# Decays and mask as one operand of 100 rows, and the last modulation row summed in the down projection

## The chip, the cores and the metric

The kernel runs on all 8 cores of one Trainium2 chip. Each core has its own instruction streams for TensorE (PE), VectorE (DVE), ScalarE (ACT), GpSimd (POOL) and SyncE (SP) and 16 DMA engines; the cores exchange nothing. The metric is the device time of the slowest core in microseconds (us). Before the change the median of three runs is 1102.58 us (1100.63, 1102.58 and 1103.93).

## The reference, cut to what matters

One layer of a hybrid trunk over 512 latent tokens and 256 context tokens of width 2048. A modulation (six vectors `mod` of 2048, from SiLU(c) times `w_ada`) scales, shifts and gates the two sub-layers:

```
y = token_mixer(modulate(x, mod, 0), modulate(xc, mod_c, 0), ...)
x = layer_norm(ALPHA * x + mod[..., 2, :] * y, ln1_g, ln1_b)
f = conv_ffn(modulate(x, mod, 3), ...)
x = layer_norm(ALPHA * x + mod[..., 5, :] * f, ln2_g, ln2_b)
```

The token mixer is latent attention (8 heads) beside a bidirectional mLSTM (4 heads). For token t, source s and a direction, the mLSTM weighs q(t).k(s) by exp(a(s) - m(t)). Here a(s) comes from the gates' running sums, m(t) is the running maximum, and latent sources on the wrong side of t are masked (-1e30). Each direction's sum is divided by max(|den|, exp(-m)). `mod[5]`, the last gate row, is wanted only behind the down projection of the MLP.

## The kernel before, in words

Each core computes 64 latent tokens and a neighbour on either side (NT = 66 rows). Everything that depends on all tokens is repeated on every core, and each core streams all weights. The order of the work on each engine is written out by hand; engines meet at semaphores only.

Stages, with their times in the profile: the first two modulation vectors and the early projections (0 to about 165 us); the remaining projections of the mixer (to 441); attention scores, softmax and context (to 496); the four mLSTM heads (496 to 543); attention values, turned weights and row sums (543 to 554); token sums and values, 16 steps (554 to 626); output projection, join and first layer norm (to 700); the MLP's gate and up products (to 960) and the down projection with the last norm (to 1106).

**Modulation beside the rest.** Rows 2 to 5 of the modulation are not TensorE work: VectorE multiplies tiles of 128x1024 weights by a scalar per partition and adds them up (`add_ada`, L1143), 8 parts of 16 tiles. GpSimd fetches the tiles. The last 32 tiles, the two halves of row 5, are the late ones (`add_ada_late`): 10 in the softmax, 8 behind it, and 4, 4, 4 and 2 in heads 0 to 3. Their four slots `late_w` are refilled as they are read. `sum_late` (L1651) then sums both accumulators over the partitions with TensorE: four fp32 products of 512 columns, which the trace shows as eight. `keep_mod_row5` (L1178) adds the bias on VectorE. It is wanted at `DOWN0 + 22`, where TensorE spreads it over the partitions.

**A head of the mLSTM** (`front(hd)`, L1799), in TensorE's order: queries (L1806), keys (L1762), own queries picked (L1815), `decays(hd, 0)` and `decays(hd, 1)`, scores (L1829); then the weights of the head before are turned (`turn_weights`, L1835). The decays put a(s), a row of one partition, on all 66 rows by a product with a selector. To keep precision the row is split in two fp32r parts, `arow_hi` and `arow_lo`, each on 4 partitions; the mask comes by a third product with an identity of 66 rows. Each direction is three parts of 256 columns with 2, 3 and 3 products:

```
nc.tensor.matmul(dst, who, arow_hi[:, d, cols], start=True, stop=False)
mm = nc.tensor.matmul(dst, who, arow_lo[:, d, cols], start=False, stop=(part == 0))
if part:
    mm = nc.tensor.matmul(dst, ident_r[:], mask_r[:, d, (part - 1) * half:part * half], start=False, stop=True)
```

ScalarE exponentiates each direction (L909). VectorE multiplies by the scores (L1322, two pieces), makes the denominators, adds both directions into `wsum`, takes the low part of the turned weights of the head before (`lo_weights`, L1313) and then adds its late tiles. So VectorE's next head can't begin before these are through.

**Behind head 3** TensorE runs the value products of attention (L1852, two halves b = 0 and 1 of four heads), turns the last weights, runs `sum_late`, waits for `w_lo_kept` (the low part of the last weights on VectorE) and starts the row sums (L1864, L1865) and the token sums (L1878 to L1880). VectorE has, in this order: the pieces of head 3, `lo_weights(2)`, two late tiles, `xn_lo(0)`, `lo_weights(3)`, `keep_mod_row5`, the low parts of the attention values, `xn_lo(1)`.

**SP's queue** issues, behind the last split projection unit: `wm`, the last bias row, the first gain and shift rows, `arow`, `wuv` (value weights), stream units 0 to 2, then, when 96 modulation tiles are done (the mask shares memory with a tile slot), the mask and the token tiles. The rest of the queue is the stream: 148 units of 1 MB in 9, later 10 slots, each asked for when `unit_done` says that its slot is free. The down projection is the last 44 units: `down_unit` reads a landed unit directly with fp32 products (L2011).

## Time and profile before

| | |
|---|---|
| median of three runs | 1102.58 us |
| the profiled execution's own time | 1107.65 us |
| its span on the slowest core (core 2) | 1106.1 us |
| spans of the 8 cores | 1083.9 to 1106.1 us |
| granted TensorE clock, mean of core 2 | 0.919 of 2.4 GHz |
| TensorE busy | 910.1 us, 82% |
| VectorE / ScalarE / GpSimd busy | 55% / 34% / 19% |
| moved by DMA | 315.74 MB, 285 GB/s over the span |
| chain that ended last | PE 48%, DMA 27%, DVE 11%, issue 5%, ACT 4% |

All times in the rows are microseconds from the start of the span of core 2. An fp32 product shows as two matmul records. An idle time in brackets is that of the engine just before the instruction, with what ended it. `PEclk` is the granted clock as a share of 2.4 GHz, so 0.50 is 1.2 GHz.

### The profile page before, as it was taken

How to read it: one execution, taken by the hardware profiler on the slowest of the kernel's cores; microseconds unless marked ns; L12 is line 12 of the kernel's file. 1: busy time of each engine (PE TensorE's matmuls, PEld its weight loads, DVE VectorE, ACT ScalarE, POOL GpSimd, SP SyncE). 2: the span in 40 equal slices, each digit the busy share in tenths (PEclk: the TensorE clock that was granted, in tenths of full speed). 3: DMA queues.
4: the chain of work that ended last, by engine and by line, in shares of the span. 5: the costliest groups of instructions: out<-in, count | busy, mean ns of one | idle time of the engine just before them, and what ended most of it. 6: DMA issues, size and time to landing. Idle time of an engine off the chain costs nothing.

```text
span 1106.1 us, 12605 instructions; the slowest of 8 cores (1083.9 to 1106.1 us)
## 1 busy us (share of the span) xinstructions
PE 910.1 (82%) x4292; PEld 569.5 (51%) x4292; DVE 610.7 (55%) x612; ACT 377.1 (34%) x401; POOL 208.4 (19%) x213
## 2 busy tenths in 40 slices
PE   3498995877999897879998897989799888876665
PEld 0265571654656876356587554655455555521211
DVE  0223235886457673576764686877987887500003
ACT  0222222431211211222232463677567766400000
POOL 0000011022112220021000000035855544410000
PEclk9898999888888788988899998899999999999998
DMA  8999969399799999677359899699999999999993
GB/s 271 327 330 330 334 213 313 97 299 311 232 289 303 307 286 294 222 223 232 115 168 295 258 321 321 224 335 346 339 332 341 323 334 345 336 337 344 339 339 115
DMA packets 60430, 315.74 MB, mean 285 GB/s; under 512 B 7225, under 2 KB 7873, under 8 KB 36031
## 3 DMA queue, kind: packets, MB, share of 16 engines
q1 hardware_dynamic: 41935, 247.81, 67.8%
q0 software_dynamic: 18432, 67.12, 19.5%
q8 instruction: 36, 0.59, 0.2%
q14 instruction: 27, 0.22, 0.1%
HBM read 314.28 MB, written 0.57 MB: 285 GB/s over the span
## 4 chain that ended last, share of the span: by engine, by line
PE 48%; DMA 27%; DVE 11%; issue 5%; ACT 4%; POOL 2%; SPq 1%; DVEq 0%; POOLq 0%; ACTq 0%
PE ps L1907 15%; DMA ring<-stream 12%; DMA wada<-ada 7%; DMA raw<-z_w 5%; DVE ring_lo L1378 4%; PE ps L1561 4%; PE ps L1526 3%; PE ps L1535 2%; ACT s_hi L946 2%; PE ps L1891 2%; DVE dve_acc L1143 2%; PE ps L1524 2%; PE ps L1560 2%; PE ps L1579 2%; DMA dve_w<-ada 2%
## 5 line engine op out<-in xcount | busy, mean ns | idle before, releaser
L1378 DVE TENSOR_TENSOR ring_lo<-ring,s_hi 128x2048 fp32r<-128x2048 f32 (+1 forms) x107 | 251.1, 2372 | 60.3 <-ACT s_hi L946 60.2
L946 ACT ACTIVATE s_hi<-ring 128x2048 fp32r<-128x2048 f32 (+1 forms) x107 | 197.7, 1862 | 74.6 <-PE ps L1907 62.9
L1907 PE MATMUL ps<-s_hi,x_st 128*128 128x512 f32 (+1 forms) x352 | 142.6, 411 | 31.4 <-DVE ring_lo L1378 31.2
L1907 PE MATMUL ps<-ring_lo,x_st 128*64 128x512 f32 (+1 forms) x352 | 137.4, 400 | 0.0
L1143 DVE SCALAR_TENSOR_TENSOR dve_acc<-dve_w,cT_s,dve_acc 128x1024 f32<-128x1024 f32 x90 | 115.2, 1280 | 28.5 <-DMA dve_w<-ada 23.9
L648 POOL DMA_DIRECT2D dve_w<-ada x96 | 51.4, 536 | 363.6 <-DVE dve_acc L1143 202.5
L2011 PE MATMUL ps<-ring,h_all 128*64 128x512 f32 x352 | 84.3, 601 | 38.3 <-DMA ring<-stream 37.2
L1049 DVE TENSOR_TENSOR w_lo<-raw,w_hi 128x1024 fp32r<-128x1024 f32 x22 | 26.9, 1224 | 156.1 <-ACT w_hi L731 156.1
L1907 PEld LDWEIGHTS ps<-s_hi,x_st 128*128 128x128 f32 (+1 forms) x352 | 58.2, 165 | 77.9 <-issue 50.9
L666 POOL TENSOR_TENSOR conv<-gT,vecs 128x256 f32<-128x256 f32 x11 | 24.4, 2215 | 282.5 <-ACT gT L993 282.5
L1424 DVE TENSOR_TENSOR down_sb<-ps,gate 128x512 f32<-128x512 f32 x2 | 1.4, 692 | 131.6 <-PE ps L2011 131.6
L2011 PEld LDWEIGHTS ps<-ring,h_all 128*64 128x64 f32 x352 | 24.8, 136 | 95.6 <-issue 95.4
L1535 PE MATMUL ps<-wada,cpad 128*32 128x512 f32 x256 | 41.8, 731 | 38.7 <-DMA wada<-ada 38.7
L731 ACT ACTIVATE w_hi<-raw 128x1024 fp32r<-128x1024 f32 x22 | 23.2, 1056 | 146.8 <-DMA raw<-z_w 146.8
L1907 PE MATMUL ps<-s_hi,x_lo 128*66 128x512 f32 x176 | 71.0, 404 | 0.0
L1907 PEld LDWEIGHTS ps<-ring_lo,x_st 128*64 128x64 f32 (+1 forms) x352 | 48.6, 138 | 24.7 <-issue 1.8
L1579 PE MATMUL ps<-raw,h_own 128*66 128x512 f32 x96 | 49.9, 656 | 8.1 <-DMA raw<-z_w 7.1
L1560 PE MATMUL ps<-hT_hi,w_hi 128*128 128x256 f32 x112 | 37.6, 335 | 16.4 <-DVE w_lo L1049 16.4
L1561 PE MATMUL ps<-hT_hi,w_hi 128*128 128x512 f32 x112 | 49.2, 440 | 0.0
L1561 PE MATMUL ps<-hT_lo,w_hi 128*128 128x512 f32 x112 | 49.2, 439 | 0.0
L1561 PE MATMUL ps<-hT_hi,w_lo 128*128 128x512 f32 x112 | 49.0, 437 | 0.0
L1143 DVE SCALAR_TENSOR_TENSOR dve_acc<-late_w,cT_s,dve_acc 128x1024 f32<-128x1024 f32 x30 | 38.4, 1281 | 7.3 <-DMA late_w<-ada 5.6
(281 smaller groups left out, 1622.6 us busy)
## 6 DMA issues: line engine op xcount, KB each, us to landing
ring<-stream SPq DMA_DIRECT2D x148, 1024.0 KB, 14.9
dve_w<-ada POOLq DMA_DIRECT2D x96, 512.0 KB, 7.9
wada<-ada SPq DMA_DIRECT2D x32, 1024.0 KB, 15.4
raw<-z_w SPq DMA_DIRECT2D x56, 512.0 KB, 7.9
late_w<-ada POOLq DMA_DIRECT2D x32, 512.0 KB, 5.5
wv<-w_v SPq DMA_DIRECT2D x16, 512.0 KB, 5.3
xT_s<-xT SPq DMA_DIRECT2D x4, 1536.0 KB, 18.3
xnat_s<-xnat SPq DMA_DIRECT2D x16, 384.0 KB, 8.7
```

Of the source, the lines that this page charges most:

```text
L648: pool.dma_start(dve_w[m % ADA_SLOTS][:], io["ada25"][i, k]).then_inc(dve_w_in[m % ADA_SLOTS], 16)
L946: nc.scalar.activation(s_hi[:, n % HI, cols], ring[SLOT_OF[n]][:, cols], ACT.Copy).then_inc(s_hi_ready, 1)
L1049: nc.vector.tensor_tensor(w_lo[:, s % 2, :], raw[:, n % RAWS, :], w_hi[:, s % 2, :].bitcast(F32), ALU.subtract).then_inc(lo_ready, 1)
L1143: nc.vector.scalar_tensor_tensor(acc[:], w[:], cT[:, k:k + 1], acc[:], ALU.mult, ALU.add)\
L1378: nc.vector.tensor_tensor(ring_lo[SLOT_OF[n]][:, cols], ring[SLOT_OF[n]][:, cols], s_hi[:, n % HI, cols].bitcast(F32), ALU.subtract).then_ ...
L1526: mm = nc.tensor.matmul(ps[:, 2 * p + i, :], lhs, hh[:, kt, CTX:TOK], start=first, stop=last)
L1535: mm = nc.tensor.matmul(ps[32 * k:32 * k + 32, 6, :], cpad[:, 4 * s + k, :], wada[:, s, k, :], start=(s == 0), stop=(s == 3))
L1560: nc.tensor.matmul(ps[:, 2 + x, 0:CTX], lhs, hh[:, kt, 0:CTX], start=first, stop=last)
L1561: mm = nc.tensor.matmul(ps[:, x, :], lhs, hh[:, kt, CTX:TOK], start=first, stop=last)
L1579: mm = nc.tensor.matmul(ps[0:NT, bank, :], h_own[:, flat(kt, NT)], raw[:, n % RAWS, e * 512:(e + 1) * 512], start=(kt == 0), stop=(kt == K ...
L1907: mm = nc.tensor.matmul(dst[0:rows, :], lhs, w[:, cols], start=first and p == 0, stop=last and p == len(stationary) - 1)
L2011: mm = nc.tensor.matmul(ps[r * OWN:(r + 1) * OWN, c, :], h_all[:, f, :], ring[SLOT_OF[n]][:, cols], start=(f == 0), stop=(f == FC - 1))
```

## The change

The two fp32r parts of the decays and the mask become one operand `decay_r` of 100 partitions: the mask on rows 0 to 65, the decays' high part on 66 to 69, zeros from 70 to 95 and the low part on 96 to 99. The selector gets the same 100 rows (identity, ones, zeros, ones), so that one product does what three did: each direction is one product of 256 columns and one of 512. The mask gains 256 zero columns for the context, and the operand lies in memory that is free earlier, so its loads are issued earlier in SP's queue; ScalarE rounds rows 0 to 95 in one copy. The copy of the identity goes.

`sum_late` moves behind unit 16 of the down projection, into another bank, and `keep_mod_row5` to the end of VectorE's stream work; the bias row is loaded at MLP unit 60. The turning of the last weights moves between the two halves of the attention values. The input arrays change with it (`sel` [4, 264] to [100, 264], `mask` [66, 2, 512] to [96, 2, 768]).

```diff
@@ -58,6 +58,8 @@
 TILES = [(a, min(a + 106, ROWS)) for a in range(0, ROWS, 106)]
+D_HI, D_LO = NT, 96
+D_ROWS = D_LO + 4
 HROWS = ML_HEADS * NT
@@ -308,25 +310,21 @@
     own = at("own_s", [P, LB, NT], 193.5)
-    mask = at("mask_s", [NT, 2, LAT], 194.5625)
     mod_row = [at("mod_row0", [4, 512], 203), at("mod_row1", [4, 512], 205)]
-    mod_row5 = at("mod_row5", [4, 512], 172)
-    bias5 = at("bias5", [4, 512], 28)
+    mod_row5 = at("mod_row5", [4, 512], 148)
     gain_rows = at("gain_rows", [4, 512], 30)
     xnat = at("xnat_s", [P, XN, TOK], 40)
-    arow = at("arow", [ML_HEADS, 2, TOK], 52)
-    arow_lo = at("arow_lo", [ML_HEADS, 2, TOK], 52, F32R)
-    arow_hi = at("arow_hi", [ML_HEADS, 2, TOK], 58, F32R)
-    mask_r = at("mask_r", [NT, 2, LAT], 194.5625, F32R)
-    sel_r = at("sel_r", [ML_HEADS, ML_HEADS * NT], 191.6875, F32R)
-    ident_r = at("ident_r", [NT, NT], 192.71875, F32R)
+    decay = at("decay", [D_ROWS, 2, TOK], 52)
+    decay_r = at("decay_r", [D_ROWS, 2, TOK], 52, F32R)
+    decay_top = at("decay_top", [D_ROWS, 2, TOK], 58, F32R)
+    sel_r = at("sel_r", [D_ROWS, ML_HEADS * NT], 191.6875, F32R)
     ones_r = at("ones_r", [P, P], 207.25, F32R)
@@ -575,17 +573,18 @@
             sp.dma_start(wm[:], io["w_m"]).then_inc(mem_in, 16)
-            sp.dma_start(bias5[:], io["bias25"][3]).then_inc(row_in, 16)
             for dst, row in [(gain_rows, 0), (shift_rows, 1)]:
                 sp.dma_start(dst[:], io["ln"][row].rearrange("(a m) -> a m", m=512)).then_inc(ln1_in, 16)
+            for rows in (slice(0, D_HI), slice(D_HI + 4, D_LO)):
+                sp.dma_start(decay[rows], io["mask"][rows]).then_inc(mask_in, 16)
             sp.wait_ge(arow_sent, 16)
-            sp.dma_start(arow[:], arow_d).then_inc(mem_in, 16)
+            for r in (D_HI, D_LO):
+                sp.dma_start(decay[r:r + 4], arow_d).then_inc(mask_in, 16)
             sp.dma_start(wuv[:], io["w_uv"]).then_inc(mem_in, 16)
             sp.wait_ge(dve_ada_done, IN_STREAM * KT)
-            sp.dma_start(mask[:], io["mask"]).then_inc(mask_in, 16)
             for k in range(XN):
@@ -617,10 +616,11 @@
                 if n == JOIN - 1:
-                    sp.wait_ge(row_ready, IN_STREAM + 2)
+                    sp.wait_ge(dve_ada_done, ADA_PARTS * KT)
                     sp.dma_start(gain_r[:], io["ln"][0].partition_broadcast(NT)).then_inc(ln1_in, 16)
                 if n == GATE0 + 60:
+                    sp.dma_start(mod_row5[:], io["bias25"][3]).then_inc(row_in, 16)
@@ -864,8 +864,8 @@
-            act.wait_ge(mem_in, 48)
-            nc.scalar.activation(arow_hi[:], arow[:], ACT.Copy).then_inc(decay_hi, 1)
+            act.wait_ge(mask_in, 64)
+            nc.scalar.activation(decay_top[D_LO:], decay[D_LO:], ACT.Copy).then_inc(decay_hi, 1)
@@ -887,8 +887,7 @@
-            act.wait_ge(mask_in, 16)
-            nc.scalar.activation(mask_r[:], mask[:], ACT.Copy).then_inc(mask_ready, 1)
+            nc.scalar.activation(decay_r[0:D_LO], decay[0:D_LO], ACT.Copy).then_inc(mask_ready, 1)
             for hd in range(ML_HEADS):
@@ -906,7 +905,7 @@
                     x = 6 * d
-                    nc.scalar.activation(expo[:, d, :], ps[0:NT, x:x + 2, :].rearrange("p a b -> p (a b)")[:, 0:TOK],
+                    nc.scalar.activation(expo[:, d, :], ps[0:NT, x:x + 2, :].rearrange("p a b -> p (a b)")[:, CTX:],
                                          ACT.Exp, bias=tok[:, 4 * d + hd:4 * d + hd + 1]).then_inc(decay_ready, 1)
@@ -1179,7 +1178,7 @@
                 dve.wait_ge(row_in, 64)
-                nc.vector.tensor_tensor(mod_row5[:], ps[0:4, 2, :], bias5[:], ALU.add).then_inc(row_ready, 1)
+                nc.vector.tensor_tensor(mod_row5[:], ps[0:4, 6, :], mod_row5[:], ALU.add).then_inc(row_ready, 1)
@@ -1297,7 +1295,8 @@
             dve.wait_ge(decay_hi, 1)
-            nc.vector.tensor_tensor(arow_lo[:], arow[:], arow_hi[:].bitcast(F32), ALU.subtract).then_inc(decay_lo, 1)
+            nc.vector.tensor_tensor(decay_r[D_LO:], decay[D_LO:], decay_top[D_LO:].bitcast(F32), ALU.subtract)\
+              .then_inc(decay_lo, 1)
             dve.wait_ge(p_turned, len(TILES))
@@ -1348,7 +1347,6 @@
             lo_weights(ML_HEADS - 1)
-            keep_mod_row5()
@@ -1487,6 +1485,7 @@
+            keep_mod_row5()
             dve.wait_ge(ln2_in, 32)
@@ -1651,8 +1650,8 @@
                 pe.wait_ge(dve_ada_done, KT * ADA_PARTS)
-                sum_rows(2, dve_acc[0], 0, True, False)
-                sum_rows(2, dve_acc[1], 1, False, True).then_inc(dve_summed, 1)
+                sum_rows(6, dve_acc[0], 0, True, False)
+                sum_rows(6, dve_acc[1], 1, False, True).then_inc(dve_summed, 1)
@@ -1751,7 +1750,7 @@
             def keys(hd):
-                pe.wait_ge(mem_in, 48)
+                pe.wait_ge(mem_in, 32)
                 if hd == 0:
@@ -1786,14 +1785,8 @@
             def decays(hd, d):
                 who = sel_r[:, hd * NT:(hd + 1) * NT]
-                half = LAT // 2
-                for part in range(3):
-                    cols = slice(part * CTX, (part + 1) * CTX)
-                    dst = ps[0:NT, 6 * d + part // 2, part % 2 * CTX:(part % 2 + 1) * CTX]
-                    nc.tensor.matmul(dst, who, arow_hi[:, d, cols], start=True, stop=False)
-                    mm = nc.tensor.matmul(dst, who, arow_lo[:, d, cols], start=False, stop=(part == 0))
-                    if part:
-                        mm = nc.tensor.matmul(dst, ident_r[:], mask_r[:, d, (part - 1) * half:part * half], start=False, stop=True)
+                nc.tensor.matmul(ps[0:NT, 6 * d, CTX:], who, decay_r[:, d, 0:CTX], start=True, stop=True)
+                mm = nc.tensor.matmul(ps[0:NT, 6 * d + 1, :], who, decay_r[:, d, CTX:], start=True, stop=True)
                 mm.then_inc(a_done, 1)
             def front(hd):
@@ -1843,7 +1836,7 @@
             pe.wait_ge(s_used, ML_HEADS)
-            pe.wait_ge(mem_in, 48)
+            pe.wait_ge(mem_in, 32)
             for b in range(2):
@@ -1852,10 +1845,10 @@
                 mm.then_inc(y_done, 1)
-            pe.wait_ge(w_lo_kept, ML_HEADS - 1)
-            turn_weights(ML_HEADS - 1)
-
-            sum_late()
+                if b == 0:
+                    pe.wait_ge(w_lo_kept, ML_HEADS - 1)
+                    turn_weights(ML_HEADS - 1)
+
             pe.wait_ge(w_lo_kept, ML_HEADS)
@@ -1867,9 +1860,7 @@
                 pe.wait_ge(xn_lo_ready, k + 1)
-                if k == 1:
-                    pe.wait_ge(row_ready, IN_STREAM + 1)
-                elif k >= 2:
+                if k >= 2:
                     pe.wait_ge(g_ready, k - 1)
@@ -2022,6 +2013,10 @@
                         turn_up(j - 1)
+                if n == DOWN0 + 16:
+
+                    pe.wait_ge(upT_kept, CT)
+                    sum_late()
                 if n == DOWN0 + 22:
@@ -2119,9 +2114,10 @@
         swap[m + 16 if m % 32 < 16 else m - 16, m] = 1.0
-    sel = np.zeros((ML_HEADS, ML_HEADS, NT), np.float32)
+    sel = np.zeros((D_ROWS, ML_HEADS, NT), np.float32)
     for hd in range(ML_HEADS):
-        sel[hd, hd] = 1.0
+        sel[0:NT, hd] = np.eye(NT)
+        sel[D_HI + hd, hd] = sel[D_LO + hd, hd] = 1.0
     pick = np.zeros((P, 4, 4), np.float32)
@@ -2156,9 +2152,9 @@
     s = np.arange(LAT)
-    mask = np.zeros((NT, 2, LAT), np.float32)
-    mask[:, 0][s[None, :] > tokens[:, None]] = MASKED
-    mask[:, 1][s[None, :] < tokens[:, None]] = MASKED
+    mask = np.zeros((D_LO, 2, TOK), np.float32)
+    mask[0:NT, 0, CTX:][s[None, :] > tokens[:, None]] = MASKED
+    mask[0:NT, 1, CTX:][s[None, :] < tokens[:, None]] = MASKED
     valid = np.eye(NT, NP, dtype=np.float32)
```

## Rows read from the trace of the kernel before

**Rows 1.** Core 2: us; busy PE, PEld, DVE, ACT, POOL; PEclk; DMA share; GB/s.

```profile
430.00:483.00 53.00, 41.40 (x178) 22.39 (x178) 27.62 (x44) 15.36 (x32) 5.29 (x10) 0.91 0.74 227
...
496.00:543.00 47.00, 43.91 (x218) 29.61 (x218) 31.69 (x51) 15.95 (x24) 6.80 (x13) 0.85 0.70 212
543.00:554.00 11.00, 10.85 (x58) 7.85 (x59) 7.84 (x14) 1.17 (x3) 0.00 (x0) 0.84 0.00 0
...
700.00:960.00 260.00, 228.99 (x1023) 142.51 (x1021) 209.62 (x86) 181.40 (x138) 132.90 (x72) 0.99 0.98 332
...
960.00:1078.00 118.00, 81.37 (x344) 26.28 (x346) 0.22 (x1) 2.98 (x6) 4.53 (x7) 1.00 1.00 339
```

**Rows 2.** Timeline of TensorE, down projection (start, us, what, idle before).

```profile
1006.50 1.94 PE L2011 MATMUL ps<-ring,h_all 128*64 128x512 f32 x8 [0.95 <-DMA ring<-stream]
...
1026.60 1.98 PE L2031 MATMUL ps<-mod_row,spread_s 4*128 4x512 f32 x4
```

**Rows 3.** Timeline of VectorE: first piece of each head.

```profile
505.52 0.95 DVE L1322 SCALAR_TENSOR_TENSOR expo<-ps,expo 66x768 f32<-66x768 f32 x1 [5.41 <-PE ps L1829]
...
517.38 0.95 DVE L1322 SCALAR_TENSOR_TENSOR expo<-ps,expo 66x768 f32<-66x768 f32 x1 [1.84 <-PE ps L1829]
...
530.14 0.95 DVE L1322 SCALAR_TENSOR_TENSOR expo<-ps,expo 66x768 f32<-66x768 f32 x1 [2.20 <-PE ps L1829]
...
541.00 0.95 DVE L1322 SCALAR_TENSOR_TENSOR expo<-ps,expo 66x768 f32<-66x768 f32 x1 [0.30 <-PE ps L1829]
```

**Rows 4.** Timeline of TensorE: decay products, scores, row sums.

```profile
499.88 0.33 PE L1793 MATMUL ps<-arow_hi,sel_r 4*66 4x256 f32 x1
...
500.50 0.34 PE L1796 MATMUL ps<-mask_r,ident_r 66*66 66x256 f32 x1
500.77 0.33 PE L1793 MATMUL ps<-arow_hi,sel_r 4*66 4x256 f32 x1
...
502.82 2.59 PE L1829 MATMUL ps<-kT,qsel 128*66 128x512 f32 x4
...
539.44 1.45 PE L1829 MATMUL ps<-kT,qsel 128*66 128x512 f32 x4
...
552.46 0.39 PE L1864 MATMUL ps<-WT_hi,ones_r 128*128 128x264 f32 x1
...
554.03 0.29 PE L1878 MATMUL ps<-WT_hi,x_nat_hi 128*128 128x264 f32 x1
```

**Rows 5.** Busy time in short stretches of the heads (columns as rows 1).

```profile
503.00:505.40 2.40, 2.40 (x5) 1.01 (x4) 0.00 (x0) 0.90 (x1) 0.00 (x0) 0.50 1.05 338
...
513.20:517.80 4.60, 4.60 (x16) 2.41 (x15) 2.65 (x3) 1.46 (x2) 1.59 (x3) 0.50 0.99 276
...
526.90:529.80 2.90, 2.90 (x7) 1.22 (x6) 1.04 (x1) 0.90 (x1) 1.06 (x2) 0.50 0.81 253
```

**Rows 6.** DMA issues of 430 to 560 us, by line.

```profile
late_w<-ada POOLq DMA_DIRECT2D x29, 512.0 KB, 5.4
```

**Rows 7.** Timeline of TensorE behind head 3.

```profile
543.10 5.41 PE L1852 MATMUL ps<-ctxT,wuv 128*128 128x96 f32 x32 [1.83 <-DVE expo L1322]
...
548.94 3.59 PE L1636 MATMUL ps<-dve_acc,pick_s 128*4 128x512 f32 x8
```

**Rows 8.** Timeline of VectorE behind head 3.

```profile
545.65 0.56 DVE L1313 TENSOR_TENSOR WT_lo<-ps,WT_hi 128x396 fp32r<-128x396 f32 x1
...
549.58 0.57 DVE L1313 TENSOR_TENSOR WT_lo<-ps,WT_hi 128x396 fp32r<-128x396 f32 x1
```

**Rows 9.** Timeline of ScalarE ahead of head 0.

```profile
478.88 1.47 ACT L868 ACTIVATE arow_hi<-arow 4x1536 fp32r<-4x1536 f32 x1
...
498.13 0.60 ACT L896 ACTIVATE qnat<-ps 128x512 f32<-128x512 f32 x1 [1.32 <-PE ps L1806]
```

**Rows 10.** Timeline of SP's queue.

```profile
436.30 0.31 SPq L588 DMA_DIRECT2D mask_s<-mask  x1
```

**Rows 11.** The page's costliest groups: the first stage's weights.

```profile
L1535 PE MATMUL ps<-wada,cpad 128*32 128x512 f32 x256 | 41.8, 731 | 38.7 <-DMA wada<-ada 38.7
```

More of the change, by code:

```diff
@@ L237 @@
     "bias25": [4, 4, 512], "xT": [P, KT, TOK], "xnat": [KT, P, TOK], "z_w": [NU, P, 1024],
-    "kr_rot": [ROPE, 2 * LAT + ROPE], "b_gate": [ML_HEADS, 4], "sel": [ML_HEADS, ML_HEADS * NT], "pick": [P, 4, 4], "spread": [4, 2, P],
+    "kr_rot": [ROPE, 2 * LAT + ROPE], "b_gate": [ML_HEADS, 4], "sel": [D_ROWS, ML_HEADS * NT], "pick": [P, 4, 4], "spread": [4, 2, P],
     "w_uv": [P, KVK, HEADS * VD], "w_m": [P, 2, ML_HEADS, 2, P], "w_v": [KT, P, ML_INNER],
     "stream": [NW, P, D], "ln": [4, D], "fold": [P, NT + OWN],
-    "x_own": [NT, D], "xT_own": [P, KT, NT], "rot_own": [ROPE, 2, NT], "own": [P, LB, NT], "mask": [NT, 2, LAT],
+    "x_own": [NT, D], "xT_own": [P, KT, NT], "rot_own": [ROPE, 2, NT], "own": [P, LB, NT], "mask": [D_LO, 2, TOK],
     "valid": [NT, NP], "order": [NT, NT],
@@ L270, in build_program @@
     pick = at("pick_s", [P, 4, 4], 2.4375)
-    sel = at("sel_s", [ML_HEADS, ML_HEADS * NT], 2.5)
+    sel = at("sel_s", [D_ROWS, ML_HEADS * NT], 2.5)
     gbias = at("gbias", [ML_HEADS, 4], 3.5625)
@@ L1264, in _ @@
             nc.vector.tensor_copy(sel_r[:], sel[:])
-            nc.vector.tensor_copy(ident_r[:], ident[0:NT, 0:NT])
             nc.vector.tensor_copy(ones_r[:], ones[:])
@@ L2138, in shape_constants @@
     return {"ident": np.eye(P, dtype=np.float32), "kr_rot": np.concatenate([cos, sin, swap], axis=1),
-            "sel": sel.reshape(ML_HEADS, -1), "pick": pick, "spread": spread, "fold": fold, "order": order}
+            "sel": sel.reshape(D_ROWS, -1), "pick": pick, "spread": spread, "fold": fold, "order": order}
 def fold_quarters():
```

## The prediction

> **What bounds the kernel now.** I read the busy time by stage first [rows 1]. From 700 us on the transfers run 98 to 100% of the time at 332 to 339 GB/s, and in the down projection TensorE takes 1.94 us per unit and then waits for the next megabyte [rows 2]. So the end comes when the stream of 148 weight units has landed. The transfers are not the bound before that: their share is 0.74 from 430 to 483 us, 0.70 in the four mLSTM heads (496 to 543 us) and 0.00 from 543 to 554 us [rows 1]. The edited products lie in the last two. There a microsecond saved starts everything behind it a microsecond sooner, the requests for stream units too, since they wait for slots that TensorE frees.
>
> In the heads, two engines take turns. TensorE is busy for 43.91 of 47.00 us [rows 1]. VectorE does 10.02 us of work for head 0 (517.38 - 1.84 - 505.52), 10.56 for head 1 and 10.56 for head 2, and ahead of heads 1, 2 and 3 it waits 1.84, 2.20 and 0.30 us for the scores of L1829 [rows 3]. Four late modulation tiles are in each such piece. So TensorE sets the pace, but VectorE is close behind and becomes the next limit.
>
> **The decay products.** Head 0's two directions take 16 products of 256 columns from 499.88 to 502.82 us, 2.94 us for 4096 columns [rows 4]. The new ones have 2 x (256 + 512) = 1536 columns. Their nearest rows are the row sums, the same kind of product at 128 rows: 12 of 264 columns from 552.46 to 554.03 us, 0.131 us each, 0.50 ns per column [rows 4]. Hence 0.76 us, 2.2 us saved per head. Bounds: a mask product of 66 rows holds TensorE 0.27 us for 256 columns (500.50 to the next at 500.77), which gives 1.6 us and a saving of 1.3; no row streams faster than the row sums, so above 2.2 there is nothing. I take 2.2, since the mask product stands between operands of 4 and of 66 rows and the row sums, like the new ones, keep one height.
>
> **What of that reaches the end.** Head 0's scores come 2.2 us sooner and VectorE's first piece starts at 503.3 instead of 505.52. From there VectorE works through: 503.3 + 10.02 + 10.56 + 10.56 = 534.4 for the start of head 3, where it was 541.00. That is 6.5 us: 2.2, and the waits of 1.84, 2.20 and 0.30 that shrink to nothing. The remaining TensorE saving is lost to VectorE. TensorE can follow: 43.91 less 4 x 2.2 is 35.1 us of work in a stretch of 40.4. One more term is open. The granted clock stood at 0.50 (1.2 GHz) during head 0's scores, from 503.0 to 505.4, right behind the 3 us of decay products, and again in heads 1 and 2 [rows 5]; they took 2.59 us, and 1.45 in head 3 at 2.4 GHz [rows 4]. If the short decays leave the clock up, head 0 gives 1.1 us more, 7.6 in all. Between 6.5 and 7.6 I take 6.9.
>
> The late tiles of the next head must be there sooner: their slots are refilled as they are read, one head (10.5 us instead of about 12) ahead, against 5.4 us from issue to landing [rows 6]. No wait.
>
> **The late modulation sums and the turned weights.** After head 3, TensorE runs the value products of attention from 543.10 for 5.41 us, turns the weights (0.43 us, 548.51 to 548.94), runs the late sums (3.59 us from 548.94) and begins the row sums at 552.46 [rows 4, 7]. These need the low part of the last weights, which VectorE had at 549.58 + 0.57 = 550.15 [rows 8]. In the new order TensorE does half of the value products until 545.8, waits for the low part of head 2 until 545.65 + 0.56 = 546.2, turns the weights until 546.7 and ends the other half at 549.4. VectorE is unmoved there: two late tiles and the first input tile lie ahead of its 549.58. So the row sums start at 550.3, 2.2 us sooner; the other 1.4 us of the late sums becomes a wait for VectorE. On VectorE the addition of the last modulation row, which waited for the late sums, is gone too, and the low parts behind it move up by the same. Bounds: if the clock is low in the row sums, which had 3.59 us of dense products ahead of them, they cost 1.6 us more (gain 0.6); 2.4 at best.
>
> **The sums in their new place.** Unit 16 of the down projection starts at 1006.50 us. There TensorE idles 0.95 us ahead of its 1.94 [rows 2], and 81.37 us of work in 118 [rows 1] make 1.0 us of idle per unit, so 3.6 us of sums is caught up within four units. Behind them in its queue stand only the next units. A slot comes free 3.6 us late once, with nine more in the ring. VectorE has nothing to do there, and the row is wanted 20 us later, at 1026.60 [rows 2]. Cost 0; without the cover of the transfers 3.6 us. The new wait for the last turned up projection is for a copy that ScalarE makes two units into the down projection. The bias row is one 8 KB issue on SP at MLP unit 60, 0.3 us beside a queue that waits for slots. SP's wait ahead of the first gain rows now asks for the last late tile, which lies ahead of the 549.58 on VectorE, while the issue comes with stream unit 24. The wait dropped ahead of token sum 1 is for rows folded during the softmax, long met.
>
> **Loads and copies.** The mask load (66 rows of 4 KB, issued at 436.30) becomes one of 396 KB and one of 156 KB, and the decay rows two of 24 KB. This is 0.32 MB more, 1.0 us at 332 GB/s. SP issues two more, 0.3 us each, ahead of the value weights and three stream units. They are read first at 478.88 by ScalarE, over 40 us later [rows 9, 10], with the transfers at 0.74: 0, at most 1.0. ScalarE's mask copy grows from 1024 to 1536 elements, which took 1.47 us for the decay rows, so by about 0.5 us; it has 1.32 us of idle behind it [rows 9]: 0. The selector grows from 4 to 100 rows, 0.10 MB more, in the first stage, where TensorE waits 38.7 us for its weights [rows 11]: 0.3 us, between 0 and 0.6. The copy of the identity (under 0.2 us on VectorE) goes where VectorE is ahead: 0.
>
> **Sum.** 6.9 + 2.2 - 0.3 = 8.8 us. The profiled execution took 1107.65 us (span 1106.1 and 1.55 around it), 5.1 above the median of 1102.58; it would take 1098.9, and the median 1093.8.
>
> **Rivals.** (a) The joint product costs what the mask product does, 1.6 us per head. Then 1.3 is saved per head and TensorE stays the limit: 1.3 x 3 + 0.3 = 4.2, with 2.2 - 0.3 it is 6.1, 1096.5. For it: the 0.27 us spacing. Against it: products of 128 rows run at 0.13. 14%.
>
> (b) The gain is absorbed by the stream. Its transfers fill 378 us; if they ran 2% slower because all cores ask sooner and closer together, about 8 us would go: 1101.5. For it: the share of 0.98 to 1.00. Against it: units are requested on freed slots, and the bytes are the same. 12%.
>
> (c) Slower, by the clock. In the heads TensorE will wait for VectorE more often. Of its 43.91 us some 9.9 were at 1.2 GHz; at full clock it would be 39, less 8.8 is 30.1 us. All of it at 1.2 GHz would be 60.3 us, against 47.0 now: 13.3 us lost, with the 1.9 gained elsewhere 1114. It decides once more than 19 of the 30 us run low. For it: the idle grows from 3.1 to about 5 us. Against it: from 430 to 483 us TensorE was busy only 78% and had a clock of 0.91 [rows 1]. The Trainium skill, TensorE: Matmul & The Clock Gate (section "A second HAM failure mode: psum-queue depth-cycling"), says that short idle moments between groups of products can make the clock swing between its levels and cost throughput; by that rule the change would buy idle time and pay in clock, 1114 at worst, while by the row of 430 to 483 us it costs nothing. 6%.
>
> **Numbers.** My forecast has 68%, with its own range from 1091.5 to 1096. About 0.3%, 3.3 us, is what a measurement of this kernel can tell from no change. Faster by more than that: 68 + 14 = 82%. Within it: (b), 12%. Slower: 6%. The range runs from the largest gain (7.6 + 2.4, 1092.6) less the 2 us by which runs lie under their median, to (a) with row sums at the low clock (1098.1) plus 1.4: 1090.5 to 1099.5. It leaves (b) and (c) out, 18%.
>
> **What would show it.** In the new profile: decays under 0.9 us per head; VectorE pieces 10.0 to 10.6 us apart with waits under 0.3 us ahead of heads 1 to 3; head 3's start to row sums 9.3 us instead of 11.5; the late sums near unit 16 with TensorE again waiting for the stream within four units; 700 to 1078 us unchanged in length. Wrong would be: waits for scores still above 1 us (a), the stages up to 626 us shorter but a lower rate behind (b), or a clock under 0.7 from 496 to 535 us (c).

## The result and the profile after

The changed kernel takes 1094.58 us (median of six runs, 1090.78 to 1096.35); the kernel before took 1103.26 us beside it (six runs, 1100.63 to 1105.51). The ratio is 0.992 with a 95% interval of 0.9895 to 0.9943, so 8.7 us or 0.8% faster. The forecast was 1093.8, in a range of 1090.5 to 1099.5. Medians here count every run; some runs came out in a slower state of the chip, and the ratios leave those out, so a ratio need not be the quotient of the medians beside it.

The profiled execution took 1092.54 us; its slowest core is core 4. Two lines of its page, span and busy time:

```profile
span 1090.9 us, 12509 instructions; the slowest of 8 cores (1077.1 to 1090.9 us)
...
PE 885.3 (81%) x4244; PEld 552.3 (51%) x4244; DVE 611.4 (56%) x611; ACT 377.3 (35%) x401; POOL 207.1 (19%) x213
```

First the busy time by stage, core 4 (columns as in rows 1). The five stretches are the four heads, behind head 3 up to the second token sum, the token sums, MLP gate and up products, and the down projection:

```profile
489.00:527.00 38.00, 31.65 (x170) 22.39 (x170) 30.39 (x47) 16.27 (x25) 7.02 (x13) 0.91 0.76 250
...
527.00:541.60 14.60, 11.82 (x68) 11.63 (x68) 10.19 (x20) 3.87 (x8) 0.00 (x0) 0.65 0.09 33
541.60:610.00 68.40, 63.06 (x400) 52.43 (x401) 37.50 (x64) 20.95 (x31) 0.00 (x0) 0.98 0.80 258
684.00:944.00 260.00, 229.38 (x1027) 142.11 (x1025) 211.27 (x87) 182.67 (x139) 131.68 (x72) 0.99 0.98 330
944.00:1062.00 118.00, 83.99 (x348) 26.38 (x348) 0.87 (x2) 2.98 (x6) 4.51 (x7) 1.00 0.99 337
```

In the heads TensorE is no longer the busier engine by much: 31.65 us in 38.00 against VectorE's 30.39, where it was 43.91 in 47.00 against 31.69 [rows 1]. The two last stretches have the length and the rates of before. The middle is new: behind head 3 the granted clock is 0.65 on average.

TensorE in heads 0 and 2:

```profile
492.98 0.31 PE L1788 MATMUL ps<-decay_r,sel_r 100*66 100x256 f32 x1
493.13 0.39 PE L1789 MATMUL ps<-decay_r,sel_r 100*66 100x512 f32 x1
493.36 0.28 PE L1788 MATMUL ps<-decay_r,sel_r 100*66 100x256 f32 x1
493.48 0.39 PE L1789 MATMUL ps<-decay_r,sel_r 100*66 100x512 f32 x1
493.70 1.45 PE L1822 MATMUL ps<-kT,qsel 128*66 128x512 f32 x4
...
510.56 1.95 PE L1808 MATMUL ps<-own_s,qnat 128*128 128x66 f32 x8 [3.29 <-DVE WT_lo L1312]
512.26 0.46 PE L1788 MATMUL ps<-decay_r,sel_r 100*66 100x256 f32 x1
...
513.58 2.76 PE L1822 MATMUL ps<-kT,qsel 128*66 128x512 f32 x4
```

Four products take 0.72 us (493.70 - 492.98) where sixteen took 2.94 [rows 4], and head 0's scores now take 1.45 us, not 2.59. Head 2 shows something that the prediction did not have: TensorE waits 3.29 us for the low part of head 0's turned weights before it may pick head 2's own queries, and then works at half clock, so that the same scores take 2.76 us.

VectorE, first piece of each head:

```profile
495.27 0.95 DVE L1321 SCALAR_TENSOR_TENSOR expo<-ps,expo 66x768 f32<-66x768 f32 x1 [0.79 <-PE ps L1822]
...
505.21 0.95 DVE L1321 SCALAR_TENSOR_TENSOR expo<-ps,expo 66x768 f32<-66x768 f32 x1
...
516.46 0.95 DVE L1321 SCALAR_TENSOR_TENSOR expo<-ps,expo 66x768 f32<-66x768 f32 x1 [0.69 <-PE ps L1822]
...
526.93 0.95 DVE L1321 SCALAR_TENSOR_TENSOR expo<-ps,expo 66x768 f32<-66x768 f32 x1
```

The waits of 1.84, 2.20 and 0.30 us [rows 3] have become 0, 0.69 and 0. The heads follow each other in 9.94, 11.25 and 10.47 us.

Behind head 3, TensorE and then VectorE:

```profile
529.02 3.70 PE L1845 MATMUL ps<-ctxT,wuv 128*128 128x96 f32 x16 [3.66 <-DVE expo L1321]
532.51 0.87 PE L1828 MATMUL ps<-ident,wsum 66*128 66x66 f32 x6
533.17 3.67 PE L1845 MATMUL ps<-ctxT,wuv 128*128 128x96 f32 x16
536.55 0.57 PE L1857 MATMUL ps<-WT_hi,ones_r 128*128 128x264 f32 x1
```

```profile
535.50 0.56 DVE L1312 TENSOR_TENSOR WT_lo<-ps,WT_hi 128x396 fp32r<-128x396 f32 x1
```

The row sums come 9.6 us after head 3's first piece (536.55 - 526.93), against 11.5 before [rows 3, 4]. They follow the value products without a wait. VectorE was through at 536.06, so it was not VectorE but the values at half clock that set the time: 3.70 and 3.67 us for what took 5.41 in all [rows 7]. On cores 1 and 2 the first half took only 2.26 and 2.56 us, the second 3.67 as everywhere.

The late sums in the down projection:

```profile
992.24 1.94 PE L2002 MATMUL ps<-ring,h_all 128*64 128x512 f32 x8 [0.99 <-DMA ring<-stream]
994.10 3.60 PE L1635 MATMUL ps<-dve_acc,pick_s 128*4 128x512 f32 x8
997.63 5.74 PE L2002 MATMUL ps<-ring,h_all 128*64 128x512 f32 x24
1004.66 1.94 PE L2002 MATMUL ps<-ring,h_all 128*64 128x512 f32 x8 [1.29 <-DMA ring<-stream]
```

Three units run back to back behind the sums, and at the fourth TensorE waits for the stream again.

**One measure for all kernels.** One execution's span varies by more than the parts of this change: head 0 begins on average (eight cores) at 489.3 us in the profile before, at 484.8 after, and at 481 to 488 in the experiments, for reasons that lie ahead of the edited code. So I time each stage on each core from head 0's first query product and take the mean of the eight. In us:

| kernel | VectorE's first piece of heads 0, 1, 2, 3 | row sums | first token values |
|---|---|---|---|
| before | 9.29, 21.21, 33.34, 44.60 | 56.43 | 63.50 |
| after | 6.05, 15.98, 27.23, 37.71 | 47.30 | 54.68 |
| decays alone | 6.05, 15.99, 27.23, 37.71 | 49.61 | 56.69 |
| late sums and turn alone | 9.14, 21.09, 32.48, 44.71 | 54.29 | 62.07 |
| after, turn put back | 6.05, 15.99, 27.23, 37.71 | 47.49 | 55.09 |
| after, decays issued 4 times | 8.12, 18.05, 28.69, 39.33 | 48.82 | 56.36 |
| after, late sums 4 times | 6.05, 15.99, 27.23, 37.71 | 47.29 | 54.68 |
| after, own queries in another bank | 6.04, 15.98, 26.45, 36.92 | 46.57 | 54.25 |
| after, thin tiles in the heads | 6.04, 13.45, 22.91, 31.57 | 40.64 | 48.49 |
| after, attention values early | 6.05, 15.98, 27.04, 37.51 | 47.01 | 55.21 |
| tiles moved, own queries in another bank | 6.04, 13.35, 21.11, 28.84 | 38.16 | 45.76 |
| the same, attention values early | 6.05, 13.36, 21.10, 28.84 | 36.40 | 44.25 |
| after, once more | 6.28, 16.21, 27.17, 37.64 | 47.18 | 54.60 |

Up to the first token values the change gains 63.50 - 54.68 = 8.8 us, and the medians of whole runs differ by 8.7.

From the row sums to the last down product it is 536.7 us before and 538.6 after, and 532.9 to 535.2 in all the other kernels, those whose row sums come 9 to 11 us sooner than after's among them. The changed kernel's own two profiles differ by 3.5 us here (538.6 and 535.2), so this length is known to some 3 us only; within that, what is gained ahead isn't taken back by the stream.

### The profile page after: what moved, and what is told of

Same layout as the page of the kernel before. It is cut to its first block, busy times and chain, and to the rows that moved or that the text cites. A ratio compares the mean times of both kernels' runs of the same rounds, so it can differ in the third digit from the quotient of the medians.

```text
span 1090.9 us, 12509 instructions; the slowest of 8 cores (1077.1 to 1090.9 us)
## 1 busy us (share of the span) xinstructions
PE 885.3 (81%) x4244; PEld 552.3 (51%) x4244; DVE 611.4 (56%) x611; ACT 377.3 (35%) x401; POOL 207.1 (19%) x213
## 4 chain that ended last, share of the span: by engine, by line
PE 45%; DMA 29%; DVE 13%; issue 6%; ACT 4%; POOL 2%; SPq 1%; DVEq 0%; POOLq 0%; ACTq 0%
PE ps L1898 15%; DMA ring<-stream 12%; DMA wada<-ada 7%; DMA raw<-z_w 6%; DVE ring_lo L1376 4%; PE ps L1525 3%; DVE dve_acc L1142 3%; PE ps L1560 3%; PE ps L1534 2%; PE ps L1882 2%; ACT s_hi L945 2%; PE ps L1523 2%; DMA wv<-w_v 2%; PE ps L1578 2%; PE ps L1559 2%
## 5 line engine op out<-in xcount | busy, mean ns | idle before, releaser
L1578 PE MATMUL ps<-raw,h_own 128*66 128x512 f32 x96 | 46.2, 611 | 9.1 <-DMA raw<-z_w 7.2
L1560 PE MATMUL ps<-hT_hi,w_hi 128*128 128x512 f32 x112 | 46.5, 415 | 0.0
L1560 PE MATMUL ps<-hT_lo,w_hi 128*128 128x512 f32 x112 | 46.3, 413 | 0.0
L1560 PE MATMUL ps<-hT_hi,w_lo 128*128 128x512 f32 x112 | 46.1, 412 | 0.0
L1142 DVE SCALAR_TENSOR_TENSOR dve_acc<-late_w,cT_s,dve_acc 128x1024 f32<-128x1024 f32 x30 | 38.5, 1282 | 8.0 <-DMA late_w<-ada 6.0
```

The costliest lines, as they stand in the source:

```text
L1142: nc.vector.scalar_tensor_tensor(acc[:], w[:], cT[:, k:k + 1], acc[:], ALU.mult, ALU.add)\
L1560: mm = nc.tensor.matmul(ps[:, x, :], lhs, hh[:, kt, CTX:TOK], start=first, stop=last)
L1578: mm = nc.tensor.matmul(ps[0:NT, bank, :], h_own[:, flat(kt, NT)], raw[:, n % RAWS, e * 512:(e + 1) * 512], start=(kt == 0), stop=(kt == K ...
```

## The experiments

Times of whole runs are given with the kernel before on the same chip. Where only one or two runs stand behind a total, I draw on the table alone.

**1. The decays alone.** The change without its second half: late sums, last modulation row and turned weights stay where they were before.

```diff
+            pe.wait_ge(w_lo_kept, ML_HEADS - 1)
+            turn_weights(ML_HEADS - 1)
+            sum_late()
             pe.wait_ge(w_lo_kept, ML_HEADS)
...
-                if n == DOWN0 + 16:
-                    pe.wait_ge(upT_kept, CT)
-                    sum_late()
```

> The joint decay operand alone; late sums, turned weights and bias row as before the change. The stage from head 0's first query product to the first product of token sum 1 was 61.2 us before and is 52.4 with the whole change. Theory (decays set the start of head 3, the sums what lies behind it): head 3's VectorE piece at +37.7 as with the whole change, from there to the row sums 11.5 as before, so the stage takes 54.1 and the time is 1096.3. Rival (the late sums are hidden as soon as VectorE is the limit): stage 52.4 to 53, 1094.6. Rival (most of the gain is the sums'): head 3 at +43 or later, stage 59, 1101.

Measured: head 3 starts at 37.71, exactly as in the whole change, 6.9 us before the old kernel; row sums at 49.61. Total 1091.72 us against 1103.88, ratio 0.989 (0.9814 to 0.9971). All of the gain in the heads is that of the decays, and it does not hide the late sums: row sums come 11.9 us behind head 3, where 11.5 was expected.

**2. The late sums and the turn alone.** The kernel before, with these moved as in the change.

> Late sums, bias row and turned weights as in the change; decays and mask as before it. Theory: head 3's VectorE piece at +45.0 as before, row sums 9.6 behind it instead of 11.4, stage 59.4, time 1101.4. The clock dips of before (scores of heads 0 to 2 at 1.2 GHz, 2.6 us each) are all there. Rival (the dips came from the order of the work behind the heads): scores at 1.45 us.

Measured: head 3 at 44.71 as before, row sums at 54.29, 2.1 us sooner; first token values 1.4 sooner. In the other pair (decays alone against after) it is 2.3 and 2.0 us. Total 1099.3 against 1103.88, ratio 0.999 (0.9954 to 1.003), too wide to show 2 us. The two halves add: 6.9 and 2.1 to 2.3 make 9.0 to 9.2, and the whole change has its row sums 9.1 us sooner. Here too the values ran mostly at half clock and row sums came 9.6 us behind head 3. The low clock in the heads did not stay where it was before: head 2's scores took 1.45 us on two cores, and head 3's 2.77 on five.

**3. The turn put back behind both halves of the values.**

```diff
-                if b == 0:
-                    pe.wait_ge(w_lo_kept, ML_HEADS - 1)
-                    turn_weights(ML_HEADS - 1)
+            pe.wait_ge(w_lo_kept, ML_HEADS - 1)
+            turn_weights(ML_HEADS - 1)
```

> The whole change, but the last weights are turned behind both halves of the attention values, as before. Theory (the low part of the last weights on VectorE sets the row sums, and the turning feeds it): value products of 5.4 to 7.4 us from +39.7 end at +45.2 to +47.1, turning 0.5 to 0.9, ScalarE 0.7, VectorE 0.7, so row sums at +47.5 to +49.5 against +47.3: 0.2 to 2.2 later. Rival (TensorE's own queue sets them, the order is of no account): row sums within 0.2 of +47.3.

Measured: row sums at 47.49, so the new place of the turn is worth 0.2 us on average. That is a mean of two cases: on four cores they start at 47.1, 0.2 us sooner than in the change, and on the other four at 47.9. Core 0, of the first kind, TensorE:

```profile
521.78 0.54 PE L1828 MATMUL ps<-ident,wsum 66*128 66x66 f32 x6
523.84 0.36 PE L1856 MATMUL ps<-WT_hi,ones_r 128*128 128x264 f32 x1 [1.52 <-DVE WT_lo L1312]
```

On this core the values took 5.41 us in all, with the clock at 1.00 for their first 1.5 us and at 0.50 for the next three, though the wait ahead of them was the same 3.66 us as in the change. The row sums then wait for VectorE, as I had thought they would in the change itself. They start at 47.09 there. On the other four cores the values took about 6.2 us.

**4. Every decay product issued four times** (same result, about the 2.9 us per head of the kernel before). It asks whether the length of that stretch or the kind of its products brought the low clock in the scores.

```diff
+                for _ in range(4):
                     nc.tensor.matmul(ps[0:NT, 6 * d, CTX:], who, decay_r[:, d, 0:CTX], start=True, stop=True)
```

> The whole change with each decay product issued four times (same result): 16 products per head, 6144 columns, about 2.9 us of TensorE as before the change, but of 100 rows instead of 4 and 66. Theory A (the clock fell behind the old products because they used few rows): the clock stays at 2.4 GHz through head 0's scores, 1.45 us, and head 0's VectorE piece starts at +8.3. Theory B (the time of fp32r products alone lets it fall): scores 2.4 to 2.6 us at 1.2 GHz, piece at +9.4 as before. Both: from head 1 on VectorE's pieces stay 10 to 10.6 apart under A, 11.9 to 12.7 under B.

Measured, core 4: the sixteen products run from 492.46 to 495.26 at a granted clock of 1.00, and the scores behind them take 1.45 us, in all four heads on all eight cores.

```profile
492.46 0.31 PE L1789 MATMUL ps<-decay_r,sel_r 100*66 100x256 f32 x1
492.61 0.39 PE L1790 MATMUL ps<-decay_r,sel_r 100*66 100x512 f32 x1
...
495.03 0.39 PE L1790 MATMUL ps<-decay_r,sel_r 100*66 100x512 f32 x1
495.26 1.45 PE L1823 MATMUL ps<-kT,qsel 128*66 128x512 f32 x4
```

In the kernel before, 2.94 us of products of 4 and 66 rows were followed by scores of 2.59 us at 1.2 GHz [rows 4, 5]. 2.8 us of products of 100 rows are not. So it isn't the time that the decays take, and head 0 gets the clock's share on top: 1.1 us on core 2, 0.9 on average (its scores took 1.89 to 2.61 us on the eight cores of the kernel before). What it is in the old products is not separated: they have fewer rows, and their height changes from one to the next. Nor do they bring the low clock every time, for in head 3 the same sixteen were followed by scores of 1.45 us on five of eight cores [rows 4]. The extra 2.1 us per head move head 3 by only 1.6 us: in heads 1 to 3 they lie in TensorE's waits, and head 2's low clock is gone, its wait for the low part of the weights being down from 3.29 to 1.29 us (core 4).

**5. The late sums issued four times over.**

```diff
+                for _ in range(3):
+                    sum_rows(6, dve_acc[0], 0, True, False)
+                    sum_rows(6, dve_acc[1], 1, False, True)
```

> The changed kernel with the late modulation sums issued four times over behind unit 16 of the down projection (14.4 us of TensorE instead of 3.6; the same result). Theory A (in the new place they lie beside the weight stream, whose units leave about 1 us of idle each): nothing is lost, the down projection keeps its 118 us within 0.5, and TensorE waits for units again 12 to 16 units further on. Theory B (a late slot delays the stream): the down projection is 3 to 11 us longer.

Measured, core 4:

```profile
971.23 13.90 PE L1635 MATMUL ps<-dve_acc,pick_s 128*4 128x512 f32 x32
985.05 10.52 PE L2005 MATMUL ps<-ring,h_all 128*64 128x512 f32 x48
...
1006.49 1.94 PE L2005 MATMUL ps<-ring,h_all 128*64 128x512 f32 x8 [0.27 <-DMA ring<-stream]
```

Even 13.9 us of sums are caught up after some eleven units (the first wait comes 23 us behind the sums on average), and from the row sums to the last down product it is 532.9 us, not more than in any other kernel. So the new place costs nothing that can be seen, with room to spare.

**6. Own queries in another bank.** TensorE waited for the low part of the weights only because this product shared a PSUM bank with them.

```diff
-                if hd >= 2:
-                    pe.wait_ge(w_lo_kept, hd - 1)
...
-                    mm = nc.tensor.matmul(ps[:, 3, 416:416 + NT], ...
+                    mm = nc.tensor.matmul(ps[:, 2, 0:NT], ...
```

> The changed kernel, with one wait less: the product that picks the own queries goes into another PSUM bank, so that from head 2 on it no longer waits for the low part of the weights turned a head earlier (in the changed kernel TensorE waits 3.3 us there, then runs at 1.2 GHz, and VectorE waits 0.69 us for head 2's scores). Theory A (a TensorE wait of some 3 us, not the thin decay products, brings the low clock of head 2; VectorE paces the heads): the scores of all four heads take 1.45 us, VectorE's wait ahead of head 2 goes, head 3 starts 0.7 us sooner against head 0's first query product (37.0 instead of 37.7). Theory B (idle of TensorE in the heads makes the clock fall wherever it lies, since VectorE sets the pace): the wait only moves, scores of one head still take 2.6 us or more, head 3 starts at 37.4 to 38.

Measured, core 4, head 2:

```profile
506.46 1.00 PE L1806 MATMUL ps<-own_s,qnat 128*128 128x66 f32 x8
...
508.11 1.46 PE L1820 MATMUL ps<-kT,qsel 128*66 128x512 f32 x4
510.02 0.56 PE L1826 MATMUL ps<-ident,wsum 66*128 66x66 f32 x6 [0.45 <-DVE WT_lo L1312]
```

Without the wait of 3.29 us no head runs at half clock: scores of 1.45 to 1.48 us in all heads on all cores, head 3 at 36.92, 0.8 us sooner. The first theory holds. Taking the wait away also rearranges what lies around it, so this shows that wait and low clock go together, and by their order in time which comes first.

**7. Thin tiles in the heads.** The 14 late tiles of the heads are applied to 8 of 1024 columns; the rest of the last modulation row is left out. The tiles are still loaded.

```diff
-                    add_ada_late(m)
+                    add_ada_late(m, slice(0, 8))
```

> The changed kernel with the 14 late modulation tiles of the heads applied to 8 of their 1024 columns only; the rest of the last modulation row is left out, the tiles are still loaded. A tile then costs VectorE about 0.1 us instead of 1.36. Theory A (after the change VectorE's 10.5 us of work per head is the limit): the heads are paced by TensorE instead, 8 to 9 us apart at full clock, head 3 starts at 31 to 33 us against head 0's first query product instead of 37.7, and the row sums follow it by less than 9.6. Theory B (TensorE or ScalarE is still the limit and VectorE only looks full): head 3 starts later than 36.

Measured: head 3 at 31.57 instead of 37.71. VectorE's work was the limit in the changed kernel. Head 1 follows head 0 by 7.3 us; the later ones by some 9 us, for a new reason. VectorE, core 4:

```profile
496.72 0.23 DVE L1142 SCALAR_TENSOR_TENSOR dve_acc<-late_w,cT_s,dve_acc 128x8 f32<-128x8 f32 x1 [1.25 <-DMA late_w<-ada]
497.97 0.23 DVE L1142 SCALAR_TENSOR_TENSOR dve_acc<-late_w,cT_s,dve_acc 128x8 f32<-128x8 f32 x1 [1.02 <-DMA late_w<-ada]
499.57 0.23 DVE L1142 SCALAR_TENSOR_TENSOR dve_acc<-late_w,cT_s,dve_acc 128x8 f32<-128x8 f32 x1 [1.37 <-DMA late_w<-ada]
```

At this pace four tiles per head aren't fetched in time. The prediction's "No wait" for the late tiles held at 10.5 us per head, not at some 9.

**8. Fewer tiles in the heads.** All is computed: four tiles go ahead of the first softmax maximum, the heads keep 2, 2, 2 and 0, and four go into the token sums; own queries in another bank as in 6.

```diff
-LATE_TILES, LATE_AFTER, LATE_HEADS = [2, 2, 2, 2, 2], 8, [4, 4, 4, 2]
+LATE_FIRST, LATE_TILES, LATE_AFTER, LATE_HEADS, LATE_TOKENS = 4, [2, 2, 2, 2, 2], 8, [2, 2, 2, 0], [2, 4, 6, 8]
```

> The changed kernel with the own queries in another bank (as in the run of that alone) and fewer late modulation tiles in the heads: 4 ahead of the softmax, 10 in it and 8 behind it as before, 2, 2, 2 and 0 in heads 0 to 3, and 4 in the token sums. All is computed. VectorE's work per head falls from 10.5 to 7.8 us, TensorE's is about 8 to 9. Theory A (VectorE's tiles bound the heads, and the place of a tile is free to choose where VectorE idles): heads 8 to 9 us apart, head 3 starts at 32 to 34 instead of 37.7, row sums up to 2.7 us sooner behind it, total 4 to 7 us under the changed kernel. Theory B (what is taken out of the heads comes back elsewhere: the four tiles ahead of the softmax delay the scores of attention, or those in the token sums delay TensorE): the heads as said, but the whole within 1.5 us of the changed kernel.

Measured: heads 7.3, 7.8 and 7.7 us apart, head 3 at 28.84 and row sums at 38.16, 9.1 us before the changed kernel. Core 0, the four heads:

```profile
492.00:521.20 29.20, 27.96 (x168) 20.27 (x169) 23.26 (x41) 15.18 (x23) 3.17 (x6) 1.00 0.61 214
```

TensorE is busy for 27.96 of 29.20 us at full clock: it is the limit again, and a good one. The estimate of 8 to 9 us per head was too high. Behind head 3 only 0.3 of the up to 2.7 us came: on seven cores at least half of the values ran at half clock, and row sums started at 38.3 to 38.5; on core 4, where none did, they started at 36.48. Total 1084.79 us (median of seven) against 1102.02, ratio 0.985 (0.9808 to 0.9891).

**9. The changed kernel once more**, on the same chip and at the same time as experiment 8.

> The changed kernel itself, on the same chip and in the same rounds as the version with moved tiles, so that the two are compared there. Both theories: 8 to 10 us under the kernel before (ratio 0.991 to 0.993), and the lengths of the stages as in its first profile (head 3 at 37.7, row sums at 47.3 us against head 0's first query product).

Measured: 1092.22 us (median of twelve), ratio 0.992 (0.9877 to 0.9962), the stages within 0.3 us of its first profile's. So the kernel of experiment 8 lies 7.4 us under it by the medians, where 4 to 7 were expected; the runs scatter too widely to call it more.

**10. Attention values early.** The first half goes into a bank that is free before VectorE has read head 3's scores, and the turn comes behind both halves.

```diff
-            pe.wait_ge(s_used, ML_HEADS)
             for b in range(2):
+                if b == 1:
+                    pe.wait_ge(s_used, ML_HEADS)
...
-                        mm = nc.tensor.matmul(ps[:, 4 + b, flat(e)], wuv...
+                        mm = nc.tensor.matmul(ps[:, (2, 5)[b], flat(e)], wuv...
```

> The changed kernel with the attention values behind head 3 put elsewhere: the first half goes into a PSUM bank that is free before VectorE has read head 3's scores, so that it fills TensorE's 3.7 us of idle there, then the second half, then the turn of the last weights. Theory A (behind head 3 that idle lets the clock fall, and the values at 1.2 GHz, 8.0 us with the turn between them, set the start of the row sums): the values begin 3.7 us sooner, at 36.1 us against head 0's first query product, the row sums begin when VectorE has the low part of the last weights, at 46.8 to 46.9 instead of 47.3, and their 12 products take 1.6 us unless the clock is low there. Theory B (the clock falls whatever lies there): the values take over 7 us again and the row sums begin at 47.3 or later.

Measured, core 4:

```profile
517.16 1.98 PE L1846 MATMUL ps<-ctxT,wuv 128*128 128x96 f32 x16
520.88 2.22 PE L1846 MATMUL ps<-ctxT,wuv 128*128 128x96 f32 x16 [1.74 <-DVE expo L1320]
524.35 0.89 PE L1827 MATMUL ps<-ident,wsum 66*128 66x66 f32 x6 [1.25 <-DVE WT_lo L1311]
528.42 0.56 PE L1857 MATMUL ps<-WT_hi,ones_r 128*128 128x264 f32 x1 [3.18 <-DVE WT_lo L1311]
528.78 0.42 PE L1858 MATMUL ps<-WT_lo,ones_r 128*128 128x264 f32 x1
```

The first half of the values ran at full clock on all cores and the second on most, as the first theory has it (4.4 us in all on average over the cores instead of 7.0), but TensorE's idle moved behind them, and on this core the row sums and first token sums then ran at half clock (0.22 us from one product to the next instead of 0.12). The row sums begin at 47.01 and the token values at 55.21, 0.5 us later than in the changed kernel. Neither theory held whole: the first was right on the values, and the gain was lost again behind them. While VectorE has 9.1 us of work from head 3's first piece to the last low part (518.90 to 528.02), reordering TensorE there gives nothing.

**11. Both: tiles moved and values early.**

> The version with moved late tiles, and with the attention values moved as in the run of that alone; all is computed. There VectorE has no late tiles behind head 3, so the low part of its weights is ready about 6.8 us after head 3's first piece, while the values at 1.2 GHz held the row sums until 9.3 us after it. Theory A (the values set the row sums there): row sums at 35.5 to 36.2 us instead of 38.2, total 2 to 3 us under the version with moved tiles, about 1082.5. Theory B (VectorE or ScalarE sets them): row sums at 37.5 or later, total as that version.

Measured: row sums at 36.40, 1.8 us before experiment 8, and token values at 44.25, 1.5 sooner. The first theory asked for row sums at 35.5 to 36.2, so it missed by 0.2. Core 4 of experiment 8, whose values kept the full clock, had its row sums at 36.48 without this edit, which fits: what the edit gives the other seven is about what the low clock cost them there. Total 1085.76 (median of six) against 1101.89, ratio 0.983 (0.9773 to 0.9891). Against experiment 8 the ratios can't tell the two apart; the stage can. Both beat the kernel before and, by their medians, the changed one.

## Why the prediction was right, and where a step missed

**What bounds the kernel:** right. From the row sums on, the length does not depend on when they start within some 3 us, and the gain of the whole runs (8.7 us, 6.3 to 11.6 by the interval) is that of the stage. Rival (b), the stream that absorbs the gain, fell.

**The decay products:** right, 0.72 us per head for 0.76. Rival (a) fell with it. The rows behind it, products of one height in a row, were the ones that count. In the kernel before (TensorE, head 0, more of the products of [rows 4]):

```profile
500.06 0.28 PE L1794 MATMUL ps<-arow_lo,sel_r 4*66 4x256 f32 x1
500.18 0.28 PE L1793 MATMUL ps<-arow_hi,sel_r 4*66 4x256 f32 x1
500.30 0.27 PE L1794 MATMUL ps<-arow_lo,sel_r 4*66 4x256 f32 x1
```

Products of 256 columns follow each other in 0.12 us where the height stays at 4 rows, the next one, of 66 rows, comes 0.20 behind (500.50), and the one after that 0.27 (500.77). The Trainium skill (TensorE: Matmul & The Clock Gate, section "Step-by-step: what each phase is for") puts a product's throughput at its number of columns alone, one per cycle. The trace comes near that for the joint products (0.47 ns per column, where a cycle of 2.4 GHz is 0.42) and not for those of changing height (0.72 ns).

**Head 3's start:** predicted 6.9 us sooner, measured 6.9 (mean of the cores; 7.3 by core 2, 44.99 to 37.73). But it is a sum of two misses. I had left open 1.1 us, for the clock in head 0's scores, and had taken about a third of it. Nearly all of it came: head 0's first piece is 3.2 us sooner on average (9.29 to 6.05; on core 2 3.45, from 9.51 to 6.06), where 2.2 + 1.1 = 3.3 was the upper case. Against it stands the step that failed, "VectorE works through", with waits "that shrink to nothing": ahead of head 2 a wait of 0.69 us stayed. I had read that TensorE would have 5 us of idle in the heads, and had not asked at which instruction it would stand and what that does to its clock. It stood 3.29 us for VectorE's low part of the weights, then worked at 1.2 GHz, and was late. The wait could have been found in the code: the own queries and the turned weights share a bank. Experiment 6 shows that the 0.7 us hang on it.

**Rival (c), the clock:** this was its mechanism, in one head of four. Low-clock work was a stretch of some 6 us (510.56 to 516.8) and not the 19 us from which it would have decided; the heads' clock rose from 0.85 to 0.91. The Trainium skill (same page, section "HAM oscillation — how this bites in real kernels") describes a wait for a transfer between groups of products, behind which the next group runs at half clock. The trace agrees at two places, with waits for VectorE: 3.29 us ahead of head 2, and 3.66 ahead of the attention values, both followed by 0.50 on core 4. The fall can also come later: behind the same 3.66 us, core 0 of experiment 3 kept 1.00 for another 1.5 us.

**Late sums and turned weights:** predicted 9.3 us from head 3 to the row sums and a gain of 2.2; measured 9.6 and, by the pairs of kernels, 2.1 to 2.3. The size was helped by the kernel before, where three of eight cores had more of the low clock there than core 2: its values took 5.8 us on average and its mean length was 11.8 us; by core 2 alone, at 5.41 us, the gain is 1.9. The step that failed is "TensorE does half of the value products until 545.8", which took the 5.41 us of [rows 7] as the price of the values. That row mixes both levels. Of its 5.41 us, three ran at half clock (core 2, columns as in rows 1):

```profile
544.10:547.10 3.00, 3.00 (x16) 3.00 (x15) 2.88 (x4) 0.39 (x1) 0.00 (x0) 0.50 0.00 0
```

At full clock all 32 products take 3.89 us, as core 4 of experiment 11 shows:

```profile
513.95 3.89 PE L1854 MATMUL ps<-ctxT,wuv 128*128 128x96 f32 x32
```

In the changed kernel they ran at 1.2 GHz, 7.4 us in all on six of eight cores, and set the start of the row sums themselves, where the prediction had named VectorE. The cost is small: in experiment 4 three cores had their values at full clock (2.00 and 1.98 us), and there the row sums came 9.4 us behind head 3 instead of 9.6. The low clock stood in the bounds, but for the row sums only.

**Sums in the down projection:** right, cost 0; TensorE waited for the stream again at the fourth unit. Experiment 5 shows that four times as much costs nothing either.

**Loads and copies:** not contradicted, and not measured one by one. ScalarE's copy of 96 rows took 1.49 us and ended before the queries it might have delayed. The first stage's weights left 38.0 us of idle after and 38.7 before [rows 11], on different cores, so the 0.3 us of the selector can't be seen.

**The sum:** 8.8 predicted, 8.8 to the first token values and 8.7 between the medians. Some of that agreement is chance. In the heads two misses of about 0.7 us cancel: the open 1.1 of the clock came nearly whole (up to 7.6 instead of the 6.9 taken), and the wait of 0.69 ahead of head 2 stayed. And 9.1 us of gain at the row sums became 8.8 at the token values, as the row sums ran partly at half clock (12 of them in 1.95 us on core 4, 536.55 to 538.50, instead of 1.57), where the sum had 0.3 less for loads that no profile shows.

## What to carry to other kernels

When one engine's work shrinks, ask not only which engine is next but at which instruction the first will now stand, and whether it needs to: a shared PSUM bank made a wait of 3.3 us and a slow head of one that had no reason to wait. The edit made VectorE the bound of the heads, and moving its filler work to where it idled, with that bank, was worth about as much again as the change (7.4 us against 8.7). Price every product that follows a wait like those here (1.8 to 3.7 us) at both clock levels, look at the granted clock before taking a duration as the full-speed one (the 5.41 us of the values were not), and don't expect a reordering to help while the other engine's work fixes the end.

## What the runs showed of the hardware

- The same program kept or lost the clock at one place depending on the core. In experiment 8, TensorE's wait ahead of the attention values was 1.83 us on core 4 and on core 7; core 4 then took 2.00 us for the first half and core 7 3.70. What decided between them is open. Core 4, then core 7:

```profile
507.03 2.00 PE L1853 MATMUL ps<-ctxT,wuv 128*128 128x96 f32 x16 [1.83 <-DVE expo L1329]
```

```profile
516.64 3.70 PE L1853 MATMUL ps<-ctxT,wuv 128*128 128x96 f32 x16 [1.83 <-DVE expo L1329]
```

- TensorE's clock fell in the kernel before without a wait above 0.84 us (500 to 503 us of core 2), behind 2.94 us of products of 4 and 66 rows [rows 4, 5], and stayed up behind 2.8 us of products of 100 rows (experiment 4). In head 0 the joint operand was worth 2.2 us by its products and, on core 2, 1.1 us more by what it did to the clock.
